# Neighbourhood attention: the sum of scores and bias goes back into the scores' PSUM slot instead of four SBUF buffers

### What is the reference?

```python
s_win = jnp.einsum('brjqhd,brjkhd->bhrjqk', qg, kg).astype(jnp.float32) * scale + bias[None]
s_win = jnp.where(mask[None, None, None], s_win, NEG_INF)
s_ctx = jnp.einsum('brjqhd,bkhd->bhrjqk', qg, kc).astype(jnp.float32) * scale
p = jax.nn.softmax(jnp.concatenate([s_win, s_ctx], axis=-1), axis=-1)
o = (jnp.einsum('bhrjqk,brjkhd->brjqhd', p[..., :nw].astype(v.dtype), vg)
     + jnp.einsum('bhrjqk,brjkhd->brjqhd', p[..., nw:].astype(v.dtype), vc))
```

### Which lines change?

The bias addition writes its result over the scores in PSUM, the exponential of k = 2, 3, 4 reads the slot, and a slot is free for the next scores when its exponential is done, for all k. The buffers `sbias` and the five waits for their memory go.

```diff
-        sbias = [b.rearrange("p (h n) -> p h n", h=2) for b in (rsn_osb[:, 0:1024], xs2[:, :], rs2[:, :], vst2[:, :])]
@@ TensorE, scores
                     if R >= 3:
                         old = na_slot[l, R - 3]
-                        if old[3] < 2:
-                            e.wait_ge(ex_n, nth[old] + 1)
-                        else:
-                            e.wait_ge(add_n, 48 * (l // 2) + 3 * old[2] + old[3] - 1)
+                        e.wait_ge(ex_n, nth[old] + 1)
@@ ScalarE, exponential of k = 2, 3, 4
                         t = 48 * (l // 2) + 3 * u + k - 2
-                        e.activation(out=PT[n % 80 % 6].rearrange("p (h n) -> p h n", h=2), in_=sbias[t % 48 % 4], func=AF.Exp) \
+                        e.activation(out=PT[n % 80 % 6].rearrange("p (h n) -> p h n", h=2), 
+                                     in_=ps[:, 1024 * (R % 3):1024 * (R % 3) + 1024].rearrange("p (h n) -> p h n", h=2),
+                                     func=AF.Exp) \
                             ._wait_ge(add_n, t + 1).then_inc(ex_n, 1)
@@ VectorE, bias sum
-                    if t % 48 == 1:
-                        e.wait_ge(q_bo, 32 * (l + 1))
-                    if t % 48 == 2:
-                        e.wait_ge(q_fin, 32 * (l + 1))
-                    if t % 48 == 3:
-                        e.wait_ge(v_bf, 16 * (l + 1))
-                        e.wait_ge(v_ex, 16 * (l // 2 + 1))
-                        e.wait_ge(v_st[0], 16 * 8 * (l + 1))
-                        e.wait_ge(v_st[1], 16 * 8 * (l + 1))
-                    if t % 48 >= 4:
-                        e.wait_ge(ex_n, n_of_t[t - 4] + 1)
                     e.wait_ge(bt_ld[u % 4], 16 * (4 * (l // 2) + u // 4 + 1))
-                    e.tensor_tensor(out=sbias[t % 48 % 4], in0=S2, in1=bt[u % 4][:, :, cols], op=ALU.add) \
+                    e.tensor_tensor(out=S2, in0=S2, in1=bt[u % 4][:, :, cols], op=ALU.add) \
                         ._wait_ge(sn_mm, n + 1).then_inc(add_n, 1)
```

### Where does the old version spend its time?

The page is one execution under the profiler, slowest core; times in us unless marked ns, Lnnn a source line. Parts: engine busy times, 40 slices in busy tenths (PEclk is TensorE's granted clock), DMA queues, the critical chain, the costliest instruction groups (busy, mean ns, idle before and its releaser), DMA issues.

```text
span 2067.9 us, 36342 instructions; the slowest of 8 cores (2056.3 to 2067.9 us)
## 1 busy us (share of the span) xinstructions
PE 1902.6 (92%) x13052; PEld 936.4 (45%) x13052; DVE 961.6 (47%) x1461; ACT 1131.3 (55%) x1660; POOL 311.8 (15%) x423
## 2 busy tenths in 40 slices
PE   2799999999989878999989899999999896799999
PEld 1345665444434334444434466644444343344444
DVE  1685556532243366533257655564312335664311
ACT  2678996532046697531057799953302678963200
POOL 1443111000024300000024311100000350000000
PEclk8899999999999899999999999999999999999999
DMA  9587554385455751385454665536733657324451
GB/s 184 131 176 172 102 101 81 63 145 100 82 102 129 179 202 63 68 145 94 82 102 113 166 134 103 103 59 113 125 70 67 137 158 212 121 42 82 87 111 48
DMA packets 53768, 235.37 MB, mean 114 GB/s; under 512 B 9952, under 2 KB 10080, under 8 KB 31072
## 3 DMA queue, kind: packets, MB, share of 16 engines
q0 software_dynamic: 27824, 160.53, 43.5%
q1 hardware_dynamic: 25776, 72.51, 9.9%
HBM read 350.55 MB, written 37.75 MB: 188 GB/s over the span
## 4 chain that ended last, share of the span: by engine, by line
PE 69%; ACT 13%; issue 6%; DVE 6%; DMA 6%; POOL 0%; DVEq 0%; ACTq 0%; SPq 0%; POOLq 0%
PE ps L900 21%; PE ps L886 21%; PE ps L701 8%; ACT work L985 7%; PE ps L874 5%; PE ps L764 4%; PE ps L708 4%; PE ps L746 2%; DMA slab<-w_qk 2%; DMA nv<-vst 1%; ACT work L1003 1%; DMA nk<-work 1%; DMA slab<-w_ada 1%; PE ps L670 1%; DVE vst L1188 1%
## 5 line engine op out<-in xcount | busy, mean ns | idle before, releaser
L886 PE MATMUL ps<-hT,slab 128*128 128x512 bf16 x2048 | 446.5, 379 | 2.8 <-ACT hT L944 2.8
L900 PE MATMUL ps<-work,slab 128*128 128x512 bf16 x2048 | 443.2, 379 | 0.0
L985 ACT ACTIVATE work<-ps 128x1024 bf16<-128x1024 f32 x320 | 304.7, 1023 | 24.8 <-PE ps L746 23.4
L900 PEld LDWEIGHTS ps<-work,slab 128*128 128x128 bf16 x2048 | 200.4, 98 | 241.6
L886 PEld LDWEIGHTS ps<-hT,slab 128*128 128x128 bf16 x2048 | 199.4, 98 | 242.6 <-issue 4.6
L701 PE MATMUL ps<-hT,slab 128*128 128x512 bf16 x1024 | 255.3, 391 | 35.8 <-ACT hT L944 25.4
L764 PE MATMUL ps<-work 128*128 128x129 bf16 x2560 | 205.6, 223 | 1.0 <-DVE rsn_osb L1143 0.5
L1210 DVE SCALAR_TENSOR_TENSOR xT_sb<-ps,modT,xT_sb 128x512 f32<-128x512 f32 x64 | 48.1, 751 | 303.9 <-PE ps L900 303.9
L933 ACT ACTIVATE sqs<-xT_sb 128x512 bf16<-128x512 f32 x70 | 44.1, 630 | 257.7 <-DVE xT_sb L1210 225.9
L764 PEld LDWEIGHTS ps<-work 128*128 128x128 bf16 x2560 | 148.8, 98 | 74.0 <-issue 66.7
L701 PEld LDWEIGHTS ps<-hT,slab 128*128 128x128 bf16 x1024 | 101.9, 100 | 167.4 <-issue 55.1
(11 more groups left out here) (131 smaller groups left out, 2124.2 us busy)
## 6 DMA issues: line engine op xcount, KB each, us to landing
slab<-w_fc POOLq DMA_DIRECT2D x64, 1024.0 KB, 8.7
slab<-w_ada POOLq DMA_DIRECT2D x48, 1024.0 KB, 9.5
slab<-w_qk POOLq DMA_DIRECT2D x16, 1024.0 KB, 10.6
nk<-work SPq DMA_DIRECT2D x64, 256.0 KB, 3.1
nv<-vst SPq DMA_DIRECT2D x64, 256.0 KB, 3.2
tabs<-bias SPq DMA_DIRECT2D x16, 1024.0 KB, 7.9
hT<-bias SPq DMA_DIRECT2D x16, 1024.0 KB, 6.2
slab<-w_v POOLq DMA_DIRECT2D x8, 1024.0 KB, 9.4
```

Of the source, the lines that this page charges most:

```text
L886: ins = e.matmul(bank(n % 4), slab(it)[:, kc * 512 + (f % 4) * 128:kc * 512 + (f % 4) * 128 + 128], h3[:, kc, half(hf)], start=kc == 0, st ...
L900: ins = e.matmul(bank(g % 4), slab(it)[:, kc * 128:(kc + 1) * 128], h1T[:, kc, half(hf)], start=kc == 0, stop=kc == 31)
L985: e.activation(out=PT[n % 160 % 6], in_=ps[:, 1024 * (n % 2):1024 * (n % 2) + 1024], func=AF.Exp, scale=0.125)._wait_ge(sd_mm, n + 1).then ...
```

### How long did it take before?

| | before |
|---|---|
| time, median of 3 runs | 2072.01 us (2070.49 to 2073.16) |
| span of the profiled execution, slowest core | 2067.9 us (cores 2056.3 to 2067.9) |
| PE busy | 1902.6 us, 92% |
| ACT busy | 1131.3 us, 55% |
| DVE busy | 961.6 us, 47% |
| mean granted TensorE clock, die 0 and die 1 | 0.980, 0.980 |
| neighbourhood attention, core 7 | about 702 to 810 us and 1705 to 1812 us |
| in 742 to 762 us, of 20 us | PE 14.48, ACT 19.59, DVE 13.48 busy |

### Faster or slower?

New time over old: 1.0113, so slower.

The changed kernel took 2094.09 us (median of 4 runs, 2091.26 to 2104.70) against 2072.59 us before: a ratio of 1.0113, with a 95% interval of 1.0082 to 1.0145. Disturbed runs are left out of every ratio here; so where a median holds one, the ratio is the number to read. The profiled execution of the changed kernel took 2091.26 us, its slowest core 2 a span of 2089.7 us; the mean span over the eight cores rose from 2062.2 to 2083.0 us.

What follows compares the result with a forecast made beforehand. The prediction took ScalarE to set the pace in the steady part of both neighbourhood stages. From 2072 us it added 10 for longer units and took off 4 for the start stalls: 2078 us, range 2066 to 2088.

Steps and rivals of the forecast that it cites:

- Slower, by a longer period: Steady neighbourhood units: 6.5 us in place of 6.15 for about 28 of 32 units, plus 10 us; slower by over 0.2%, chance 0.60.
- The loop named: Steady units: k=2 exponential, k=4 scores, held products, dense stretch to the Ln, reciprocal; 6.5 us a round.
- The start: Start of both neighbourhood stages: the wait for the values' output transfer disappears, credited 1 to 3 us a layer, 4 in all.
- this limit: Stage start, layer 1: unit 2's bias landed only at 721.6, and VectorE waited 2.71 us for it even after the stall.
- Writing PSUM: Bias additions: writing PSUM may run slower or faster than the 1.21 us to SBUF; no difference counted.
- The strongest other side: TensorE's idle pieces absorb the later k=4 start, period 6.15 us, start stalls largely recovered: 2065 us; faster by over 0.2%, chance 0.17.

### Why was the prediction right in direction and wrong in size?

The main cause of the measured loss is that a score slot in PSUM is held until its exponential is done, where the addition used to free it. The kernel before with this one wait changed, its sums still in SBUF, took 2106.4 us against 2084.55 us on the same chip, a ratio of 1.0110, and the whole change gave 1.0113. Each of the two neighbourhood stages goes through 16 units of work (five score tiles k = 0, 2, 1, 3, 4, their products, and a reciprocal by Ln and Exp). The hold costs in two ways, about equal: a unit that takes 0.30 us longer, and a rest of 2.0 us of TensorE in each, after which its granted clock fell in about every fourth unit. The prediction had the first and had no term for the second.

- **Slower, by a longer period.** The forecast was 6.5 us a unit in place of 6.15, plus 10 us in all. Measured were 6.45 us, and 13 such units in each of two stages are 7.8 us. This term held.
- **The loop named.** The prediction said that "the wait that matters is the k=4 scores'", which must follow the exponential of k = 2, with the products of k = 0 and 2 behind them. That loop is there: TensorE waits 2.03 us, then works without a gap up to the Ln, and once round it is 6.46 us. But the prediction took it for the only one. In the same units the next unit's k = 1 scores need the exponential of k = 4, which ends just as TensorE comes to them; this second loop runs from the reciprocal over the multiplication and the additions of k = 3 and 4 to these scores, and it is as long. With the products of k = 0 put in their own place, which shortens the first loop, TensorE waited 0.17 us ahead of the k = 1 scores and the unit stayed at 6.45 us. Both loops hold the k = 1 scores, 0.33 us ahead of the k = 4 products that the Ln waits for; with the products of k = 4 put ahead of them the unit took 6.12 us. That the time of the named loop came out as the unit's is in part luck, since the second, which the prediction did not see, would have given the same. No run shortened the second loop alone, so that the first would by itself keep the unit at 6.45 us is read from the trace and not shown.
- **The clock, a term that was missing.** This is the step that failed. The sum took every matmul at its present length. In the kernel before the granted clock is 1.00 in the steady part of both stages, but for the last unit in 3 of 16 stages. In the changed one TensorE rests for 2.0 us in every unit, and in 3.5 of 13 units the granted clock falls to 0.50 (1.2 GHz): twelve product matmuls take 1.92 us in place of 1.06, and the unit 7.8 us. That is 3.5 times 1.38 us a stage, 9.7 us in all, and it is the larger part of why the time lay above the range, which ended at 2088 us. It was shown by filling the rest: with the k = 3 score matmuls done six times over there was no fall and the ratio was 1.0053 in place of 1.0113, with the unit still at 6.45 us. The Trainium skill, page "TensorE: Matmul & The Clock Gate", section "A second HAM failure mode: psum-queue depth-cycling", describes a kernel in which short idle times between groups of matmuls, as it cycles through PSUM banks, let the clock swing between its two levels. This case's traces agree, with 0.50 and 1.00 granted in turn.
- **The start.** The prediction credited 4 us for the wait for the values' transfer to HBM, which disappears. Nothing of it was won: the start of a stage, from the first scores to the third unit's reciprocal, took 28.2 us in place of 26.8, means of 16 stages each. The fourth addition, which had waited for the transfer, did start earlier, 8.2 us after the first scores in place of 12.6. But the seventh, which needs unit 2's bias, started after 19.2 us in place of 19.1: the wait only passed on to the bias. The prediction had named this limit and still credited half of what it left. With the transfer's wait put back the ratio was 1.0103, no higher than without it. The other 1.3 us of the longer start lie behind the seventh addition (9.0 us in place of 7.7). With the old buffers and only the slots held it was 8.6 there, so most of it comes with the hold; how much of that is the lower clock of the start (0.78 in the mean, in place of 0.85) was not tested.
- **Writing PSUM.** The prediction counted no difference for an addition that writes PSUM, and none was found: 1.22 us an addition against 1.21 to 1.225. The exponentials became shorter by 0.03 us (1.024 against 1.057). The Trainium skill, page "VectorE: DVE Perf Modes", section "The TRN2 errata — SBUF-src ops pay a fixed extra latency per instruction", gives ScalarE a lower fixed cost for a PSUM source than for an SBUF source, by 52 cycles of 1.2 GHz, an estimate of 0.04 us. The trace agrees, with 0.03 us.
- **The strongest other side** was that TensorE would absorb the later start in its idle pieces. It did not: the unit became 0.30 us longer, and the idle pieces were joined into one of 2.0 us, after which the clock fell.

The account closes: with the products of k = 4 put ahead of the k = 1 scores and TensorE's rest filled with repeated k = 3 score matmuls, the changed kernel took 2072.41 us against 2071.45, a ratio of 1.0004 (0.9993 to 1.0015).

What stays open is which property of the rests the clock answers to. One rest of 2.03 us a unit went with 3.5 falls a stage, two pieces of 0.42 and 0.98 us with 2.25, one of 1.68 us in a shorter unit with 6.1, and filled ones of 0.94 and 0.80 us with none. The longest rest alone does not rank these. Nor does the amount of work: the unit with the rest of 1.68 us had the matmuls of the kernel before in 6.12 us in place of 6.15, with 6.1 falls a stage in place of 3 in 16 stages. Filling a rest also adds work, so the filled runs do not part the two by themselves.

### What carries over to other kernels?

A buffer between two engines does more than hold data: it frees the producer's slot one step earlier. Before taking it away, list for every slot what now waits for the last reader, and look above all at what stands behind that waiting instruction in the same engine's order, here products that the next step needed and that had no part in the slot. Moving them ahead of it gave back the 0.3 us a unit here. It was half of the repair, as alone it came with more falls of the clock, 6.1 a stage in place of 3.5. Then count where the engine's idle time gathers, since a stage in which TensorE is not the bottleneck can still lose when its short idle pieces join into one.

### What did the runs show of the hardware that was not expected?

A stage in which TensorE is idle for about a quarter of the time ran at a granted clock of 1.00 (in 13 of 16 stages to its end), and the same stage with its idle pieces joined fell to 0.50 in 27% of the units. A fall cost 1.10 to 1.38 us of a unit of 6.12 to 6.45 us. Needless matmuls into a slot that was being filled anyway removed the falls and made the kernel faster by about 0.6% (from ratios of 1.0113 to 1.0053 against the kernel before, on two chips) and, with the better order, by 0.9% (1.0090 to 1.0004, on one chip).
